# Band attention scores as plain 4-byte matmuls on 64 rows instead of rounded high and low parts on 128 rows

**Profile.** The page is one execution under the profiler, slowest core; times in us unless marked ns, Lnnn a source line. Parts: engine busy times, 40 slices in busy tenths (PEclk is TensorE's granted clock), DMA queues, the critical chain, the costliest instruction groups (busy, mean ns, idle before and its releaser), DMA issues. The chain is left out here.

```text
span 1460.0 us, 30389 instructions
## 1 busy us (share of the span) xinstructions
PE 1418.2 (97%) x12680; PEld 1373.7 (94%) x12680; DVE 799.6 (55%) x1245; ACT 532.5 (36%) x892; POOL 147.8 (10%) x133
## 2 busy tenths in 40 slices
PE   7999999999999999999899999999999999999995
PEld 6999898899999999999889998989999999999995
DVE  4788766744534435344368967776453353443533
ACT  5332465743313223133153226656332231322322
POOL 0110000022020110200202000000201102002012
PEclk9999999999999999999989999999999999999998
DMA  5212343222222222222221133342222222222223
GB/s 193 74 45 65 100 149 93 74 87 88 87 88 86 87 87 88 90 90 89 64 76 48 60 97 106 92 122 73 85 90 87 87 86 86 86 86 87 88 87 107
DMA packets 60683, 129.98 MB, mean 89 GB/s; under 512 B 11984, under 2 KB 29648, under 8 KB 60592
## 3 DMA queue, kind: packets, MB, share of 16 engines
q1 hardware_dynamic: 60592, 128.69, 27.4%
HBM read 121.46 MB, written 7.21 MB: 88 GB/s over the span
## 5 line engine op out<-in xcount | busy, mean ns | idle before, releaser
L1234 PE MATMUL PS<-xhi,whi 128*128 128x272 f32 x1920 | 564.7, 294 | 10.9 <-issue 8.3
L1234 PE MATMUL PS<-xhi,wlo 128*128 128x272 f32 x1920 | 556.7, 290 | 0.0
L1234 PE MATMUL PS<-xlo,whi 128*128 128x272 f32 x1920 | 554.4, 289 | 0.0
L765 DVE TENSOR_TENSOR wlo<-raw,whi 128x1024 fp32r<-128x1024 f32 x200 | 252.7, 1264 | 378.9 <-ACT whi L495 378.2
L495 ACT ACTIVATE whi<-raw 128x1024 fp32r<-128x1024 f32 x200 | 211.6, 1059 | 605.3 <-PE PS L1234 605.0
L1234 PEld LDWEIGHTS PS<-xhi,whi 128*128 128x128 f32 x1920 | 363.3, 189 | 22.2 <-issue 17.8
L1234 PE MATMUL PS<-zhi,wlo 128*128 128x272 f32 x1280 | 370.5, 289 | 0.0
L1234 PE MATMUL PS<-zhi,whi 128*128 128x272 f32 x1280 | 368.4, 288 | 0.4 <-DVE wlo L765 0.4
L1234 PE MATMUL PS<-zlo,whi 128*128 128x272 f32 x1280 | 368.4, 288 | 0.0
L1234 PEld LDWEIGHTS PS<-xlo,whi 128*128 128x128 f32 x1920 | 363.6, 189 | 0.2
L1234 PEld LDWEIGHTS PS<-xhi,wlo 128*128 128x128 f32 x1920 | 362.9, 189 | 0.0
(11 more groups left out here) (240 smaller groups left out, 1151.9 us busy)
## 6 DMA issues: line engine op xcount, KB each, us to landing
raw<-in_wu SPq DMA_DIRECT2D x204, 512.0 KB, 3.4
Bh<-in_bias SPq DMA_DIRECT2D x16, 256.0 KB, 3.8
xin<-in_x SPq DMA_DIRECT2D x8, 256.0 KB, 4.3
ckb<-in_ck SPq DMA_DIRECT2D x8, 256.0 KB, 3.7
cvb<-in_cv SPq DMA_DIRECT2D x8, 256.0 KB, 4.3
out_k_p<-ktk SPq DMA_DIRECT2D x8, 256.0 KB, 2.4
out_v_p<-vtk SPq DMA_DIRECT2D x8, 256.0 KB, 2.4
out_y_p<-yt SPq DMA_DIRECT2D x4, 512.0 KB, 2.7
```

The costliest lines, as they stand in the source:

```text
L765: nc.vector.tensor_tensor(wlo[n % SPL][:, :], raw[n % RAW][:, :], f32(whi[n % SPL][:, :]), ALU.subtract).then_inc(sems["w_lo"], 1)
L1234: return nc.tensor.matmul(out, lhsT, rhs, start=start, stop=stop, skip_group_check=True)
```

**Starting point.**

| | before |
|---|---|
| time, median of 3 | 1462.89 us (1461.91 to 1463.42) |
| span of the profiled execution | 1460.0 us |
| TensorE matmul (PE) busy | 1418.2 us, 97% |
| weight load (PEld) busy | 1373.7 us, 94% |
| VectorE (DVE) busy | 799.6 us, 55% |
| ScalarE (ACT) busy | 532.5 us, 36% |
| mean granted TensorE clock | 0.992 |
| 960 to 1008 us (heads of layer 2): PE, DVE, ACT busy | 46.61, 35.21, 33.03 us of 48.00 |

**Reference program.**

```python
def band_attention(q, k, v, q_pos, k_pos, k_valid, rel_bias_l):
    s = jnp.einsum('bnqhd,bnkhd->bhnqk', q, k) * (HEAD_DIM ** -0.5)
    ...
    s = s + rel_bias_l.astype(jnp.float32)[:, ridx][None]
    s = jnp.where(k_valid[None, None, :, None, :], s, -1e30)
    p = jax.nn.softmax(s, axis=-1)
    return jnp.einsum('bhnqk,bnkhd->bnqhd', p, v)
...
hn = rmsnorm(x)
proj = hn @ w_in            # retention, linear attention and q, k, v of the band attention
x = x + concat(a, b, oc) @ w_out
x = x + relu(rmsnorm(x) @ w_up) ** 2 @ w_down
```

**Patch.** The `parts` steps on both engines go away, with their tiles and semaphores. TensorE waits for the eviction of the keys and queries instead, and multiplies 64 rows of the 4-byte queries by 64 rows of the 4-byte keys in one plain call per block, four calls per head instead of eight. The evictions, the softmax, the order of TensorE's steps and everything else stay.

```diff
--- before.py
+++ after.py
...
@@ -92,13 +79,8 @@
     DVE_STEPS[(_b + 2, 0)] = [("norm_s", _u)]
     DVE_STEPS[(_b + 2, 1)] = [("pv", _u)]
     ACT_STEPS[(_b + 1, 0)] = [("score", _u, 1)]
-    ACT_STEPS[(_b, 0)] = [("pv_s", _u - 1)] * (_u > 0) + [("parts", _u, 1), ("score", _u, 0)]
-    DVE_STEPS[(_b, 0)] = PE_STEPS[(_b, 0)] + [("parts", _u, 1)]
+    ACT_STEPS[(_b, 0)] = [("pv_s", _u - 1)] * (_u > 0) + [("score", _u, 0)]
     ACT_STEPS[(_b + 1, 1)] = [("turn", _u, 0), ("score_s", _u)]
-for _steps in (DVE_STEPS, ACT_STEPS):
-    for _u in range(4):
-        _slot = (15 + 3 * _u, 0)
-        _steps[_slot] = _steps[_slot] + [("parts", _u, 0)]
 SLOTS = [(n, half) for n in range(2, N_IN) for half in range(2)]
 
 
@@ -193,8 +175,6 @@
         oT = [at(f"oT{j}", [P, T], zone + j * 4 * T) for j in range(4)]
 
 
-        Qs, Kh, Kl = ([at(f"{n}{p}", [P, T], off, F32R) for p, off in enumerate(offs)] for n, offs in (
-            ("Qs", (nt_at[0], r2_at)), ("Kh", (nt_at[1], zone + 10 * 4 * T)), ("Kl", (ssum_at, zone + 11 * 4 * T))))
         G = [at(f"G{j}", [P, T], zone + (KC + j) * 4 * T) for j in range(4)]
 
         rot = [at("rot0", [P, T], arena + Z), at("rot1", [P, T], arena + Z + 4 * T)]
@@ -255,7 +235,7 @@
             "pe_tok", "tok_read", "pe_kv", "state_ready", "state_s_ready", "pe_out", "out_act", "out_dve",
             "pe_out_s", "outs_act", "outs_dve", "centred", "gn_var", "gn_act", "gn_done",
             "pe_back", "back_read", "rot_ready", "ret_scaled", "o_cleared", "s_cleared",
-            "part_hi", "part_lo", "pe_heads", "heads_act", "heads_dve", "pe_score", "score_dve", "max_ready", "exp_done", "norm_done",
+            "pe_heads", "heads_act", "heads_dve", "pe_score", "score_dve", "max_ready", "exp_done", "norm_done",
             "pe_score_s", "score_s_dve", "exp_s", "norm_s", "pe_turn", "turned", "pe_turn_s", "turned_s",
             "pe_pv", "pv_act", "pv_dve", "pe_pv_s", "pvs_act", "pvs_dve",
             "gate_act", "gate_dve", "cat_dve", "cat_hi", "cat_lo", "relu_ready", "z_hi", "z_lo", "out_dma", "stored0", "stored1", "dve_link", "act_link", "pool_link",
@@ -592,17 +572,6 @@
                                 nc.scalar.activation(oT[j][:, 0:TP], PS[:, M0 + g, :], ACT.Copy)
                                 ins = nc.scalar.activation(oT[j][:, TP:T], PS[:, M0 + 2, g * TS:(g + 1) * TS], ACT.Copy)
                                 ins.then_inc(sems["back_read"], 1)
-                        elif what == "parts":
-
-                            _, u, p = st
-                            act.wait_ge(sems["unit_read"], AQ + 3 * u + 2)
-                            if u >= 1:
-                                act.wait_ge(sems["pe_score"], 2 * (u - 1) + p + 1)
-                            q, k, _ = qkv[u % 2]
-                            r, other = slice(64 * p, 64 * p + 64), slice(64 - 64 * p, P - 64 * p)
-                            nc.scalar.activation(Qs[p][r, 0:TP], q[r, 0:TP], ACT.Copy)
-                            nc.scalar.activation(Kh[p][r, 0:TP], k[r, 0:TP], ACT.Copy)
-                            nc.scalar.activation(Kh[p][other, 0:TP], k[r, 0:TP], ACT.Copy).then_inc(sems["part_hi"], 1)
                         elif what == "heads":
                             u = st[1]
                             act.wait_ge(sems["pe_heads"], u + 1)
@@ -1046,16 +1015,6 @@
                                 nc.vector.tensor_tensor(o_v[:, a:b, :], o_v[:, a:b, :],
                                                         gst[1][:, a:b].unsqueeze(2).to_broadcast([P, b - a, HD]), ALU.mult) \
                                     .then_inc(sems["gn_done"], 1)
-                        elif what == "parts":
-
-                            _, u, p = st
-                            dve.wait_ge(sems["part_hi"], 2 * u + p + 1)
-                            q, k, _ = qkv[u % 2]
-                            r, other = slice(64 * p, 64 * p + 64), slice(64 - 64 * p, P - 64 * p)
-                            for dst, src, hi in ((Qs[p][other, 0:TP], q, Qs), (Kl[p][r, 0:TP], k, Kh),
-                                                 (Kl[p][other, 0:TP], k, Kh)):
-                                ins = nc.vector.tensor_tensor(dst, src[r, 0:TP], f32(hi[p][r, 0:TP]), ALU.subtract)
-                            ins.then_inc(sems["part_lo"], 1)
                         elif what == "heads":
                             u = st[1]
                             dve.wait_ge(sems["pe_heads"], u + 1)
@@ -1436,11 +1395,12 @@
                             _, u, p = st
                             n = 2 * u + p
                             take(0, 1, 2)
-                            pe.wait_ge(sems["part_lo"], n + 1)
+                            q, k, _ = qkv[u % 2]
+                            r = slice(64 * p, 64 * p + 64)
+                            pe.wait_ge(sems["unit_read"], AQ + 3 * u + 2)
                             for i, b, c in SCORE:
-                                w, q = (i + 1) * P, Qs[p][:, i * P:(i + 1) * P]
-                                mm(PS[:, M0 + b, c:c + w], q, Kh[p][:, 0:w], True, False)
-                                last = mm(PS[:, M0 + b, c:c + w], q, Kl[p][:, 0:w], False, True)
+                                w = (i + 1) * P
+                                last = mm(PS[:, M0 + b, c:c + w], q[r, i * P:(i + 1) * P], k[r, 0:w])
                             last.then_inc(sems["pe_score"], 1)
                             for b, done in ((0, 1), (1, 3), (2, 4)):
                                 give((b,), "score_dve", 4 * n + done)
```

**Forecast.** TensorE was taken to bound the kernel, the order of its own instructions setting the end. 1462.9 us + 14 for sixteen longer heads - 1.5 for shorter waits gave about 1475 us, between 1470 and 1479.

**Outcome.** The edit cost 1.0% of the run time.

The changed kernel takes 1477.8 us (median of 4, 1477.15 to 1478.12) against 1462.64 us for the kernel before, run beside it: a ratio of 1.0102 (95% interval 1.0088 to 1.0116), 15.2 us slower. The interval of the ratio is wider than the scatter of either kernel, so the 15.2 us are good to about 2 us.

The account below looks back on a forecast made before the run.

Parts of the forecast that it names:

- Step 1: TensorE's scores: 1280 plain columns take 2.25 us against 1.38, so a head grows about 0.87 us, sixteen heads 14 us.
- Step 2: TensorE's score calls: filling only 64 of the 128 rows changes nothing, since a pass streams the same columns.
- Step 3: TensorE's 2.8 us of waits for PT, Pr and ktk: relieved ScalarE and VectorE come earlier and give back 1.5 us.
- The rival: TensorE's scores: plain matmuls on part of the array cost 0.93 ns a column, 1.19 us a head, about 1457 us; faster 6%.

**Why the prediction was nearly right, and where it was not.**

The forecast was 1475 us, 12 us slower, with a range of 1470 to 1479. The kernel takes 1477.8 us, 15.2 us more than before.

**The main cause.** TensorE sets the end of this kernel, busy for 97% of the span, and the scores lie in its own fixed order of work. A plain 4-byte call streams its columns at about four cycles each (512 columns: two instructions 0.43 us apart) where a rounded one takes about one (512 columns: 0.24 us). The change has 1280 plain columns a head for 2560 rounded ones. With the plain calls alone, at the old depth of 128 rows, the stretch of TensorE's timeline that holds a head grew by 0.88 us, and the kernel took 1474.7 us, 11.8 us more than before. By the stretches that is 14.1 of the 17.1 us that sixteen heads grew by; waits that fell with it take off 0.9 us, and the other 1.4 us are within the interval of this time (10.7 to 15.7 us more). The Trainium skill, "FP8 and Floating Point Precision", section "TensorE Precision Notes", says that a true FP32 product takes four passes through the array; the trace agrees, with 0.86 us for a call of 512 columns, 1.68 ns a column, at a granted clock of 1.00 (2.4 GHz).

**Step 1, the price of a plain head: right in kind, too small.** The prediction took 2.25 us a head, between four cycles a column (2.13 us) and the price of another plain step in the trace (1.86 ns a column, 2.38 us), and so a growth of 0.87 us. The head measured 2.35 us where it had 1.38, and with what it delays behind it the growth is 1.07 us. The part that comes from the type, 0.88 us, was met almost exactly, but with some luck. At 128 rows the scores themselves take 2.07 us, below both bounds, and the rest of the 0.88, about 0.19 us, is a later start of the projection matmuls behind them, which the prediction didn't count. The 1.86 ns a column was not the price of a column either: of the four instructions that it was read from (two calls of 272 columns) the first three stand 0.23 us each, 1.68 ns a column for a whole call, and only the last, ahead of a step of another width, takes 0.32.

**Step 2, the depth of 64 rows: the step that failed.** The prediction said that filling only 64 of the 128 rows changes nothing, since a pass streams the same columns. Columns do cost the same: 512 of them take 0.43 us at either depth. But each score now stands as a 64-row step against the 128-row matmuls of the projection, and where the depth changes, the weight load no longer hides under the matmul ahead of it. With the old rounded calls cut to 64 rows and nothing else changed, every head measured, but for each layer's last, grew by 0.19 us and the kernel took 1464.6 us against 1462.9. Sixteen times 0.19 is 3.0 us, and the forecast was 2.8 us short; the plain kernel with 128 rows was 3 us faster than with 64. The time of the rounded kernel shows only 1.7 us of this (interval 0.1 to 2.9), as the waits ahead of each layer's last scores, 0.7 us in the two layers, shrank with it.

**Step 3, the relief of the other engines: right size, wrong reason.** The prediction gave back 1.5 us, because ScalarE and VectorE, rid of six operations a head, would be ready earlier. TensorE's waits in question did fall, from 3.2 us to 1.6. But with the plain scores in place and all of the old preparation still run, the waits for PT, Pr and ktk were the same as in the changed kernel and the time was 1477.06 us. They fall with the matmuls themselves. Those for PT and Pr fell wherever the calls were plain, as TensorE is slower then and asks later; that for ktk fell wherever they were 64 rows deep, and stayed at 0.7 us with plain calls of 128 rows, with both engines relieved. Together they fell by 2.2 us. What came with the missing preparation is 0.6 us the other way: the wait for the weights' low part is 1.0 us in both kernels without it, and 0.4 with it. Taking 32.4 us off VectorE and 27.8 us off ScalarE bought nothing that can be measured.

**The rival, rightly held to be unlikely.** The way to a faster kernel, about 1457 us, was that a plain matmul on part of the array costs half, as the attention's product of PT and vtk seems to show with 0.93 ns a column (0.90 from its start to that of the next step, as 2.37 us is the length of its record). That product alternates between the two column halves of the array, which run at once. With the scores cut into calls of half the width, ordered so that neighbours use the same half, each 512-column call took 0.86 us, as much as one of full width, and the kernel took 1501.8 us.

**The sum, made good.** 16 x 1.07 = 17.1 us, of which 14.1 are type and 3.0 depth, less 1.6 us of waits, is 15.5 us against 15.2 measured. That remainder is within the scatter of the times. The 17.1 counts all sixteen heads alike; twelve were measured at 1.07 or 1.08 us, and the last head of each layer at 0.68, which is the same with its share of the smaller wait taken off.

**What to carry to other kernels.**

Replacing two rounded high and low products by one plain 4-byte product halves the columns and quadruples their price, so it lengthens TensorE; it can only pay where the engines that prepare the parts set the pace, and here they did not. Work taken off an engine that nobody waits for is worth at most the waits that it ends, and even a wait that vanishes has to be tested: keep the old work running beside the new matmuls and see whether it comes back. When a step is put between others of another depth or width, add its seams to its columns, and read a price per column only from a row whose neighbours use the same part of the array.

**What the runs showed of the hardware that was not expected.**

- Where the depth changes between 128 and 64 rows, the weight load starts with its own matmul (at 210.00, with the old calls cut to 64 rows) instead of under the one before it (at 207.92 for a matmul at 208.04). From the second pair on, each head of the change has one such seam more than before, head 0 on its way out and head 1 on its way in, for about 0.19 us, the same for rounded and plain calls. The kernel before has the same late load at constant depth, where the projection (128 by 128) meets a step that uses 64 columns (load and matmul at 198.29, the last projection matmul at 198.07). Why the load isn't taken ahead wasn't tried.
- A plain call on 64 rows and 64 columns of the array takes as long per column as one on 128 by 128, 0.43 us for each of the two instructions of 512 columns. Narrow calls came out cheaper here only with a neighbour in the other half: a 512-column call of the upper half ran beside the lower half's last two calls.
